# Key stages of an expert layer: both input halves in one 512-column pass, the halves summed by VectorE and GpSimd in turn

## The edit

In the key stages the three 256-column products of a block become two: the high weights times both halves of the input side by side (512 columns), and the low weights times the high half (256 columns). The two halves of the bank must then be added. For even tiles ScalarE copies the upper half to SBUF and VectorE adds it to the lower half in PSUM; for odd tiles below 120 ScalarE copies both halves, and GpSimd adds them in SBUF. The GELU is then applied in place, three tiles later. GpSimd's scatters are spread between its additions. The block for the scores against the keys moves into the key stage's block, in banks 4 to 7, and the query stage already prepares the first three tiles of the key stage. The first layer's key stage takes 20 modulation blocks in place of 12, and its value stage 28 in place of 36, one in four tiles in place of one in three. `linear` can be told that the preceding step has prepared the first parts of its first tiles (`made`), which the even mixer, the cross attention and the second mixer use, and ScalarE's root table is loaded later.

```diff
@@ -402,7 +402,7 @@
         wide()
         return narrow()
 
-    def linear(self, engine, take, groups=1, rhs=None, loads=(), aside=None, per_tile=1, norm=None, squares=None, root=None, aside_act=None, issue=None, halves=None, first=None, behind=None, sums=None, parts=None, after=None):
+    def linear(self, engine, take, groups=1, rhs=None, loads=(), aside=None, per_tile=1, norm=None, squares=None, root=None, aside_act=None, issue=None, halves=None, first=None, behind=None, sums=None, parts=None, after=None, lead=False, made=(0, 0)):
...
-        following = self.segments[k + 1] if (squares is not None or aside_act is not None) and k + 1 < len(self.segments) else None
+        following = self.segments[k + 1] if (squares is not None or aside_act is not None or lead) and k + 1 < len(self.segments) else None
...
                 if halves is not None:
-                    self.make_high(act, seg, 0, 0)
+                    if made[0] < 1:
+                        self.make_high(act, seg, 0, 0)
                     for n in range(KB // 2):
                         if first is not None:
                             act.wait_ge(multiplied.sem, multiplied.at(n + 1))
                         nc.scalar.activation(pair(self.h_high, n), pair(halves, n), ACT.Identity).then_inc(rounded.sem, 1)
-                    self.make_high(act, seg, 0, 1)
-                    self.make_high(act, seg, 0, 2)
+                    for slot in range(max(1, made[0]), RING - 1):
+                        self.make_high(act, seg, 0, slot)
...
-IN_KEYS, IN_VALUES = 12, 36
+IN_KEYS, IN_VALUES = 20, 28
...
+ON_VECTOR_FROM = 120
+
+
+def added_on_pool(n):
+
+    return n % 2 == 1 and n < ON_VECTOR_FROM
+
+
+def on_vector_by(n):
+
+    return n // 2 + 1 if n < ON_VECTOR_FROM else ON_VECTOR_FROM // 2 + n - ON_VECTOR_FROM + 1
...
@@ -1223,6 +1203,7 @@
         for i in range(TOPK):
             pool.indirect_dma_start(core.table[layer], bass.IndirectOffsetOnAxis(ap=b.spot[:, h, i:i + 1], axis=0),
                                     b.expo[:, 0, h, i:i + 1], None, compute_op=ALU.add).then_inc(scattered.sem, 16)
+            yield
...
@@ -1270,15 +1256,34 @@
 
         @block.tensor
         def _(pe):
-            with pe.Fori(0, P // RING) as turn:
+            for g in range(TT * 4):
+                t, first = g // 4, (g % 4) * 4
+                if g >= 4:
+                    pe.wait_ge(kept.sem, kept.at(g - 3))
+                for q in range(4):
+                    mm = nc.tensor.matmul(score_bank(g)[:, q * KEYS:(q + 1) * KEYS],
+                                          queries[:, first + q, t * P:(t + 1) * P], keys[:, first + q, :],
+                                          start=True, stop=True)
+                mm.then_inc(scored.sem, 1)
+
+            def tile(turn, slot):
+                core.wait_turn(pe, seg, turn, slot)
+                for c in range(KB):
+                    mm = core.side_by_side(core.bank[slot], slot, c, core.h_parts[:, c], c == 0, c == KB - 1)
+                mm.then_inc(used.sem, 1)
+
+            for slot in range(RING):
+                tile(0, slot)
+            with pe.Fori(1, P // RING - 1) as turn:
                 for slot in range(RING):
-
-                    pe.wait_ge(free.sem, turn * RING + free.at(slot + 1 - RING))
-                    core.wait_turn(pe, seg, turn, slot)
-                    for c in range(KB):
-                        mm = core.product(core.bank[slot][:, 0:T], slot, (core.h_high[:, c, :], core.h_low[:, c, :]), c,
-                                          c == 0, c == KB - 1)
-                    mm.then_inc(used.sem, 1)
+                    if slot % 2:
+                        pe.wait_ge(copied_both.sem, turn * 2 + copied_both.at(slot // 2 - 1))
+                    else:
+                        pe.wait_ge(added.sem, turn * 2 + added.at(slot // 2 - 1))
+                    tile(turn, slot)
+            for slot in range(RING):
+                pe.wait_ge(added.sem, added.at(on_vector_by(P - 2 * RING + slot)))
+                tile(P // RING - 1, slot)
 
             pe.wait_ge(gated.sem, gated.at(HEADS + 1))
             transposes(core, pe, [b.chosen[:, 1, 1, :]], [core.bank[4]], turned)
@@ -1286,9 +1291,26 @@
 
         @block.scalar
         def _(act):
+            for g in range(TT * 4):
+                act.wait_ge(scored.sem, scored.at(g + 1))
+                nc.scalar.activation(core.arena[:, SCORES_AT + g * BANK:SCORES_AT + (g + 1) * BANK], score_bank(g)[:], ACT.Identity) \
+                    .then_inc(kept.sem, 1)
+            if layer == 0:
+                nc.scalar.activation(core.trig[:], angle_parts(core)[3], ACT.Sin)
+            def gelu(n):
+                if added_on_pool(n):
+                    act.wait_ge(added_pool.sem, added_pool.at(n // 2 + 1))
+                else:
+                    act.wait_ge(added.sem, added.at(on_vector_by(n)))
+                nc.scalar.activation(acts[:, n, :], acts[:, n, :], ACT.Gelu)
+
             for n in range(P):
                 act.wait_ge(used.sem, seg.first + RING + n + 1)
-                nc.scalar.activation(acts[:, n, :], core.bank[n % RING][:, 0:T], ACT.Gelu).then_inc(free.sem, 1)
+                if added_on_pool(n):
+                    nc.scalar.activation(side[n % RING], core.bank[n % RING][:, T:2 * T], ACT.Identity)
+                    nc.scalar.activation(acts[:, n, :], core.bank[n % RING][:, 0:T], ACT.Identity).then_inc(copied_both.sem, 1)
+                else:
+                    nc.scalar.activation(side[n % RING], core.bank[n % RING][:, T:2 * T], ACT.Identity).then_inc(copied.sem, 1)
                 ahead = n + RING - 1
                 if ahead < P:
                     core.make_high(act, seg, ahead - ahead % RING, ahead % RING)
@@ -1300,11 +1322,23 @@
                     nc.scalar.activation(gates(h), gates(h), ACT.Exp).then_inc(exped.sem, 1)
                 if n >= mods_from and n % 2 == 0:
                     load_later_modulation(core, act, mods.start + 2 + (n - mods_from) // 2)
+                if n >= RING - 1:
+                    gelu(n - RING + 1)
+            for n in range(P - RING + 1, P):
+                gelu(n)
 
         @block.gpsimd
         def _(pool):
             pool.wait_ge(cleared.sem, 16 * CLEARINGS * (layer + 1))
-            scatter_gates(core, pool, layer, range(HEADS))
+            scatters, done = scatter_gates(core, pool, layer, range(HEADS)), 0
+            for n in range(1, ON_VECTOR_FROM, 2):
+                pool.wait_ge(copied_both.sem, copied_both.at(n // 2 + 1))
+                nc.gpsimd.tensor_tensor(acts[:, n, :], acts[:, n, :], side[n % RING], ALU.add).then_inc(added_pool.sem, 1)
+                while done < HEADS * TOPK and done * (ON_VECTOR_FROM - 8) < (n - 7) * HEADS * TOPK:
+                    next(scatters, None)
+                    done += 1
+            for _ in scatters:
+                pass
 
         @block.vector
         def _(dve):
@@ -1314,7 +1348,17 @@
             steps = modulations(core, dve, mods)
             done, all_steps = 0, (TT * HEADS - 1) * PICK_STEPS
             dve.wait_ge(cleared.sem, 16 * CLEARINGS * (layer + 1))
+            dve.wait_ge(kept.sem, kept.at(1))
+            for _ in pick_experts(core, link, scores, 0, 0):
+                pass
+            dve.wait_ge(kept.sem, kept.at(TT * 4))
+            def add(n):
+                if not added_on_pool(n):
+                    dve.wait_ge(copied.sem, copied.at(on_vector_by(n)))
+                    nc.vector.tensor_tensor(acts[:, n, :], core.bank[n % RING][:, 0:T], side[n % RING], ALU.add).then_inc(added.sem, 1)
+
             for n in range(RING - 1, P):
+                add(n - RING + 1)
                 core.make_low(dve, seg, n - n % RING, n % RING)
...
-                if beside and n >= 9 and n % 3 == 0:
+                if beside and n >= 9 and n % 4 == 1:
```

More of the change, by code:

```diff
@@ L290, in wait_turn, with first_parts @@
         pe.wait_ge(self.sig(f"low{slot}_ready").sem, turn + (seg.first // RING + 1))
-    def first_parts(self, eng, kind):
+    def first_parts(self, eng, kind, slots=RING - 1):
         seg = self.segments[self.next_segment]
-        for slot in range(RING - 1):
+        for slot in range(slots):
             if kind == "high":
@@ L519, in _ @@
                     return
-                if squares is not None:
-                    self.prepare_root()
                 if halves is not None:
-                    self.make_high(act, seg, 0, 0)
+                    if made[0] < 1:
+                        self.make_high(act, seg, 0, 0)
                     for n in range(KB // 2):
@@ L535, in _ @@
                         nc.scalar.activation(self.h_high[:, c, :], scaled[:, c, :], ACT.Identity, bias=bias).then_inc(rounded.sem, 1)
+                if squares is not None:
+                    self.prepare_root()
                 steps = iter(()) if aside_act is None else aside_act(act)
@@ L566, in _ @@
                         first(0).then_inc(multiplied.sem, 1)
```

(46 more changed lines are left out.)

## The computation

```python
q = jnp.einsum('td,dhk->thk', x_t, w_q).reshape(T, PEER_HEADS, 2, PEER_HALF)
s = jnp.einsum('thpk,hpnk->thpn', q, sub_keys).astype(jnp.float32)
sv, si = lax.top_k(s, K)
...
gate = jax.nn.softmax(fv, axis=-1)
u = u_emb[eidx]
v = v_emb[eidx]
act = jax.nn.gelu(jnp.einsum('thkd,td->thk', u, x_t).astype(jnp.float32), approximate=False)
return jnp.einsum('thk,thkd->td', (gate * act).astype(x_t.dtype), v)
```

## Baseline

| what | value |
|---|---|
| median of three runs | 2632.35 us |
| the profiled execution, its time | 2630.99 us |
| the profiled execution, its span | 2629.2 us |
| TensorE (PE) busy | 2432.0 us, 92% |
| VectorE (DVE) busy | 1845.5 us, 70% |
| ScalarE (ACT) busy | 1315.6 us, 50% |
| GpSimd (POOL) busy | 574.5 us, 22% |
| L389 matmuls with high weights, 256 columns | x4864, 891.7 us |
| L389 matmuls with low weights, 256 columns | x2432, 693.2 us |
| L1291 GELU out of the bank, ScalarE | x256, 97.8 us, 382 ns each |
| L1224 indirect DMA, GpSimd | x256, 472.0 us, 1844 ns each |
| L1670 addition of 512 columns, GpSimd | x4, 1492 ns each |

### Profiler output for the unedited kernel

One profiled execution on the slowest core, in us unless ns is written; L12 is line 12 of the kernel. 1 busy time (PEld: TensorE's weight loads), 2 busy tenths in 40 slices (PEclk: granted clock), 3 DMA queues, 4 the chain that ended last, 5 costly groups with the idle time before them and its releaser, 6 DMA issues. The chain is left out here.

```text
span 2629.2 us, 44586 instructions
## 1 busy us (share of the span) xinstructions
PE 2432.0 (92%) x16680; PEld 2165.5 (82%) x16680; DVE 1845.5 (70%) x3792; ACT 1315.6 (50%) x2028; POOL 574.5 (22%) x392
## 2 busy tenths in 40 slices
PE   5698999998999999978999999999999987888998
PEld 4478999997877777967999998788887866877877
DVE  6787888867777776755888867666666666564754
ACT  3345665456444445644665556455555534044543
POOL 0001776764000000200676765100000020000000
PEclk9799999999999999999999999999999988999999
DMA  8755777791888885634777774577774632042555
GB/s 352 278 170 148 184 183 184 182 261 53 252 275 272 261 264 184 225 120 129 183 184 183 181 200 121 170 216 216 216 216 133 192 129 73 15 131 83 176 166 154
DMA packets 200516, 480.57 MB, mean 183 GB/s; under 512 B 54448, under 2 KB 87728, under 8 KB 199760
## 3 DMA queue, kind: packets, MB, share of 16 engines
q1 hardware_dynamic: 150960, 431.75, 52.6%
q10 hardware_dynamic: 12576, 47.29, 5.1%
q0 software_dynamic: 36864, 0.15, 3.5%
HBM read 461.15 MB, written 17.96 MB: 182 GB/s over the span
## 5 line engine op out<-in xcount | busy, mean ns | idle before, releaser
L285 DVE TENSOR_TENSOR weight_low<-weight_raw,weight_high 128x1024 fp32r<-128x1024 f32 x732 | 892.9, 1222 | 356.9 <-ACT weight_high L279 343.4
L279 ACT ACTIVATE weight_high<-weight_raw 128x1024 fp32r<-128x1024 f32 x732 | 774.2, 1059 | 693.3 <-DMA weight_raw<-peer_v_dram 348.8
L389 PE MATMUL bank<-h_parts,weight_high 128*128 128x256 f32 x4864 | 891.7, 286 | 34.6 <-DVE h_parts L572 15.5
L389 PEld LDWEIGHTS bank<-h_parts,weight_high 128*128 128x128 f32 x4864 | 768.2, 194 | 41.6 <-issue 37.3
L389 PE MATMUL bank<-h_parts,weight_low 128*128 128x256 f32 x2432 | 693.2, 285 | 0.0
L1224 POOL DMA_INDIRECT gate_table<-pick_expo,pick_spot x256 | 472.0, 1844 | 577.5 <-DVE pick_expo L1328 367.5
L389 PEld LDWEIGHTS bank<-h_parts,weight_low 128*128 128x128 f32 x2432 | 471.8, 194 | 0.0
L396 PE MATMUL bank<-h_parts,weight_high 128*128 128x512 f32 x928 | 332.3, 407 | 33.2 <-DVE weight_low L285 14.0
L1514 PE MATMUL bank<-weight_high,act_high 128*128 128x512 f32 x1024 | 320.9, 395 | 12.6 <-DVE weight_low L285 6.5
L1514 PE MATMUL bank<-weight_low,act_high 128*128 128x512 f32 x1024 | 317.4, 391 | 0.0
L1514 PE MATMUL bank<-weight_high,act_low 128*128 128x512 f32 x1024 | 317.3, 391 | 0.0
(11 more groups left out here) (360 smaller groups left out, 2616.3 us busy)
## 6 DMA issues: line engine op xcount, KB each, us to landing
weight_raw<-peer_u_dram SPq DMA_DIRECT2D x256, 512.0 KB
weight_raw<-peer_v_dram SPq DMA_DIRECT2D x256, 512.0 KB
kept<-ada_later_dram ACTq DMA_DIRECT2D x54, 512.0 KB
gate_table<-kept ACTq DMA_DIRECT2D x8, 2048.0 KB, 11.1
weight_raw<-peer_w_q_dram SPq DMA_DIRECT2D x32, 512.0 KB
kept<-gate_table SPq DMA_DIRECT2D x256, 64.0 KB, 4.3
weight_raw<-w_in_dram SPq DMA_DIRECT2D x32, 512.0 KB
weight_raw<-mlp_w_up_dram SPq DMA_DIRECT2D x32, 512.0 KB
```

Of the source, the lines that this page charges most:

```text
L279: self.nc.scalar.activation(self.high[:, slot, :], self.raw[:, slot, :], ACT.Identity) \
L285: eng.tensor_tensor(self.low[:, slot, :], self.raw[:, slot, :], self.high[:, slot, :].bitcast(F32), ALU.subtract) \
L389: mm = self.nc.tensor.matmul(out, w, x, start=(start and i == 0), stop=(stop and i == 2), skip_group_check=skip)
```

## Measured

Slower: a run takes 2.2% more time than it did.

The changed kernel takes 2686.53 us, median of four runs (2684.17 to 2692.8), against 2632.2 us for the kernel before beside it: ratio 1.0215, with a 95% interval of 1.0198 to 1.0232. It is slower. The profiled execution has a span of 2690.7 us, against 2629.2 us.

A forecast was written before the change was run, and what follows sets the result against it. TensorE was taken to bound the key stage. Gains of 24 us, 15 us and perhaps 2 us in each of three places made 46 us; with some 15 us lost to GpSimd, 2602 us was predicted, range 2575 to 2690.

The forecast's parts named there:

- the likeliest case: Key stages: scatters' idle gaps take up GpSimd's adds, GpSimd needs about today's stage time; some 15 us of gain lost.
- The rival named: Key stages: adds come on top of scatters, each stage about 425 us, kernel about 2725 us; chance of slower 0.33.
- stays just under full: Key stages: VectorE gains a 0.42 us add every second tile, about 7 us in 100, without becoming full.
- One start fewer for each block: Key stages: same columns with one matmul start fewer, some 0.012 us for each of 2 x 1024 blocks, 24 us less.
- Scores in the key block and earlier first tiles: Closes 7.64 us TensorE gap before each key stage, 15 us in all; earlier first tiles perhaps 2 us in three places.

## Review

### Why the prediction was wrong

The measured outcome, 2.15% slower, has one main cause: GpSimd had no room for the 60 additions of each key stage. Its 128 scatters had run for about 342 us in a row beside a stage of 368 us, and nothing had waited for them. Now a GELU on ScalarE waits for every second tile's addition, and through ScalarE's high part and VectorE's low part TensorE waits too. GELUs waited for GpSimd's additions 210.3 us in all, and GpSimd, after the first 11 additions of a stage, waited for no other engine. With GpSimd's additions left out the kernel took 2607.8 us, with its scatters left out 2604.1 us, and with every addition moved to VectorE, the computation complete, 2609.3 us; the changed kernel took 2686.5 us and the kernel before 2632.2 and 2629.5 us beside them. Either work alone fits, the two together do not. Letting the GELU run six tiles behind in place of three did not help: 2675.9 us, against 2673.1 us for the same kernel with three (both with 52 additions a stage on GpSimd).

**The step that failed** was the choice of the likeliest case: "if the scatters' idle gaps take up the adds, GpSimd needs about as long as the stage takes today", and some 15 us of the gain are lost. The gaps took up 21 of about 58 us: the scatters' idle time in the first key stage fell from 106.3 us only to 85.6 us. In the changed kernel a scatter cost (234.6 + 85.6) / 128 = 2.50 us, and an addition 0.97 us on top on average, where the forecast had 0.75 us. Between two of GpSimd's additions stand 128 x 2 / 112 = 2.29 scatters, so two tiles cost GpSimd 2.29 x 2.50 + 0.97 = 6.7 us (6.83 us measured), where TensorE needs 2 x 8 x 0.35 = 5.6 us. Over the 48 pairs of tiles in which GpSimd never waited for another engine, 6.83 - 5.6 = 1.2 us for each makes an estimate of 58 us. The key parts, each from the first matmul of the scores to the first that spreads the gates, took 427.0 and 424.6 us; without GpSimd's additions they took 385.3 and 379.5 us, which is 41.7 and 45.1 us less. The 15 us were too small even by the forecast's own numbers. With the additions wholly taken up, 342 us of scatters were still to be put into the 312 us of 112 tiles. A stage that follows GpSimd loses 30 us by that, and both lose 60 us, more than the whole gain of 46 us; the forecast charged 15 us.

**The rival named** in the prediction, the additions on top of the scatters and each key stage paced by GpSimd at about 425 us, was the right mechanism. From the first matmul of its first tile to the last of its last tile the first key stage took 630.8 - 218.9 = 411.9 us, against 595.4 - 224.9 = 370.5 us before. The rival's price, 2725 us, was too high by about 39 us; part of the gaps did shrink, as the 85.6 us show.

**VectorE "stays just under full"**: right in the middle of the stage, at 94.07 us of 100, and there it had room for more. Taking over all additions it was busy 97.38 us of 100, and TensorE stayed full in that stretch. It did not hold to the end of the first key stage: from 480 to 520 us VectorE was busy 39.24 us of 40 in that kernel, and TensorE 35.78 us. In the changed kernel it slowed a little while GpSimd added: its 1024-column subtraction took 1306 ns on average from 240 to 600 us, against 1226 ns before. The Trainium skill says so on the page SBUF — State Buffer, section Who interferes with whom: a VectorE instruction with two SBUF inputs contends with a GpSimd instruction that reads SBUF. The trace agrees (the longest such subtraction took 1898 ns, against 1300 ns before, and with GpSimd's additions left out the mean was 1223 ns). It is a side effect here: with the scatters left out it was still 1255 ns, and the kernel took 2604.1 us.

**One start fewer for each block, 24 us less**: the direction was right, but the size was not. From 1400 to 1500 us, in the second key stage, TensorE was full all the time in both kernels, and 569 matmuls passed with all sums on VectorE and 836 in the kernel before. That is 35.6 tiles against 34.8, or 0.3515 against 0.3589 us for a block, an estimate of 15 us over 2048 blocks; single blocks, 0.36 and 0.34 to 0.35 us apart, had given 24 us. With all sums on VectorE the kernel was 7.6 us faster than with three products and the rest of the change kept (2609.3 against 2616.9 us, a difference within what the two intervals leave open), and the key parts 0 and 4.6 us shorter. Where the rest went was not isolated; in the first key stage VectorE was busy 97% of the time in that kernel from 300 to 520 us, and TensorE fell behind towards the end of that stretch.

**Scores in the key block and earlier first tiles, 15 and 6 us**: the first tile began 6 us earlier (218.90 against 224.88 us), but the sum was too high. With the products and sums as before and all the rest of the change kept, the kernel was 12.6 us faster than before (ratio 0.9937, 0.9913 to 0.9962). The second key part became 390.9 - 382.4 = 8.5 us shorter, as expected of the closed gap; the first, which also has 8 more modulation blocks, only 390.1 - 388.7 = 1.4 us. With all sums on VectorE the whole gain was 2629.5 - 2609.3 = 20.2 us, so about half of the 46 us was there.

**The range**, 2575 to 2690 us, held the time, at its upper end; the direction was forecast wrongly, with 0.33 for slower.

### What to carry to other kernels

An engine that looks 22% busy over the kernel may be full in the one stage where new work is put on it. Count what it must do there per tile, idle gaps included as long as nothing shows that they shrink, and compare that with the pace of the limiting engine. As long as nothing waits for an engine its length costs nothing; the first thing that waits for it makes its whole queue part of the pace, and here a longer lead in between only moved the loss to a later time. A low busy share is not room: GpSimd, 71% busy in the middle of the stage, had no room for 60 additions, since new work took up only part of its idle gaps, while VectorE, 85% busy, had room for all of them there.

### What the runs showed of the hardware that was not expected

GpSimd adds two 256-column operands from SBUF in 0.73 us at least, where VectorE took 0.42 us with one operand in PSUM, and 424 ns for a subtraction of the same size from SBUF. The Trainium skill, GPSIMD Engine Reference, section Engine selection, puts elementwise additions on VectorE, since GpSimd is about twice as slow with two inputs. The trace agrees, with 0.73 / 0.42 = 1.7; but this was not what decided here, since with the scatters left out GpSimd, with its 60 additions alone, waited for ScalarE 284.4 us of the 360 us from 240 to 600 us.

The scatters' long gaps did not go away when they had more time. In 128 scatters idle time "issue" was 90.5 us when they ran in a row, and 72.7 us with GpSimd's additions between them; single gaps reached 4.7 us. What these gaps are no run here shows.
